# Order of the residual's square on ScalarE, and single instead of paired row sums on TensorE, in a one-layer decoder step

## The chip, the cores and the metric

The kernel runs on one core of a Trainium2 chip. The metric is the device time of one launch in microseconds (us), the median over the runs of a kernel. The kernel is one program in which each engine has its own list of instructions, in the order in which it is written; the engines meet only through semaphores (`wait_ge` waits until a counter is at least a value, `then_inc` raises it when the instruction has completed).

## The reference, cut to what matters

The whole computation is one inference step of a decoder layer for 1024 prompt tokens and 32 sample tokens (1056 in all, width 1024). The change lies in how two of its three residual joints are computed:

```python
def rms_norm(x, g):
    y = xf * lax.rsqrt(jnp.mean(xf * xf, axis=-1, keepdims=True) + RMS_EPS)
    return y * g
...
    merged = jnp.concatenate([att * beta_att, conv * beta_conv], axis=-1)
    h = h + rms_norm(merged @ w_out, n_mix_post)
    h = h + rms_norm(cross_attention(rms_norm(h, n_x_pre), mem_k, mem_v, w_xq, w_xo), n_x_post)
    xf = rms_norm(h, n_ffn_pre)
    f = (jax.nn.silu(xf @ w_gate) * (xf @ w_up)) @ w_down
    h = h + rms_norm(f, n_ffn_post)
```

At a joint the product `y = x @ w` is normed and added to h, and the new h is normed again for the next projection. Beside it the memory's keys and values are projected (`mem @ w_xk`, `mem @ w_xv`), which nothing of the joint needs.

## The kernel before, in words

Activations lie transposed: 128 channels on the partitions, 8 channel blocks (k = 0 to 7), 1056 tokens along the row. The tokens are cut into three chunks of 352; part 0 is chunks 0 and 1 (704 tokens), part 1 is chunk 2 (352 tokens).

A product is made in tiles of 128 output channels. Each operand in full precision is split into a high and a low part (XH and XL for the input, WH and WL for the weights), and a block is three matmuls: WH by XH, WH by XL, WL by XH. A tile over one chunk is 8 blocks, so 24 matmuls of 352 columns. Weights arrive in RAW, ScalarE copies them to WH (`high_at(t)`), and VectorE then subtracts to get WL (`low_at(t)`). There are two WH and two WL buffers, so the WH of tile t can only be written when tile t-2 is done; `high_at` waits for that.

The output projection `out` is computed as two series of 8 tiles: first part 0 of all 8 channel blocks, then part 1. Behind these 16 tiles come 16 tiles of the memory's keys and values, of 256 columns each (`mem_tile`). The steps s = 0 to 23 are the 8 tiles of part 1 and the 16 memory tiles. In their shadow the joint is worked off:

- `take` (ScalarE): square of the tile's result to TA, copy of it to Y. `add_square` (VectorE): adds TA to TB. The sum over channels and the root of part 0 are ready at step 1, of part 1 at step 9.
- `residual(stage, p, k)` (VectorE, lines 1577 and 1580): scales Y by gain and root, and adds it to H. Part 0 in steps 2 to 9, part 1 in steps 12 to 19.
- `h_square(stage, p, k)` (ScalarE, lines 1019 and 1020): waits for `residual` of the same k (`h_new`), writes the square of H over Y, and H times the next norm's gain to XH.
- `input_low` (VectorE, line 1584): XL from H and XH, one step later than the residual of the same k.
- `h_sum(stage, p, k)` (TensorE, line 1854): waits for `h_squared` and sums the square over the channels with a matrix of ones, 4 small matmuls of 88 columns for each chunk.

Every engine has this in one list, step by step. VectorE's list for a step is: residual of k = s-2, input_low of k = s-3, low_at of tile s+2, add_square of tile s. ScalarE's list for a step is: high_at of tile s+2, take of tile s, h_square of k = s-2. In `xo`, the projection behind the cross attention, the same happens in steps s = 0 to 7, with the rest of part 0 (k = 6, 7) and all of part 1 behind it, while TensorE already computes the first two tiles of the FFN's gate (`gate_step`, a block of three matmuls).

The rule that ties the lists together stands in these lines:

```python
def high_at(t):
    act.wait_ge(hi_done, t)
    act.wait_ge(tile_done, t + 1)
    copy(WH[t % 2][:, :, :], RAW[...]).then_inc(hi_done, 1)
def h_square(stage, p, k):
    act.wait_ge(h_new, KT * (2 * stage + p) + k + 1)
def low_at(t):
    dve.wait_ge(hi_done, t + 1)
def tile(t, u, xh, xl, ...):
    pe.wait_ge(split_done, t + 1 + AHEAD_RAW)
```

Of the kernel before, what the change touches and what calls it, by code (L numbers as in the profile page):

```python
# [34 lines left out]
KT = D // P  # L35
# [64 lines left out]
def hymba_step(nc, io):  # L100
    ctx = ExitStack()
    with ctx:
# [138 lines left out]
        def vec(name, i=0):  # L241
            c = VROW[name] + i
            return VECS[:, c:c + 1]
# [109 lines left out]
        S_OUT, S_XO, S_END = range(3)  # L353
# [377 lines left out]
        def _(act):  # L731
            def copy(dst, src, **kw):
                return act.activation(dst, src, ACT.Copy, **kw)  # L733
# [46 lines left out]
            def root(dst, src, s, width=D, eps=EPS):  # L780
                act.activation(dst, src, ACT.Sqrt, scale=1.0 / width, bias=eps).then_inc(s, 1)
# [216 lines left out]
            def high_at(t):  # L998

                act.wait_ge(raw_landed[t // 2 % 2], 32 * (t // 4 + 1))  # L1000
                act.wait_ge(hi_done, t)
                act.wait_ge(tile_done, t + 1)
                copy(WH[t % 2][:, :, :], RAW[t // 2 % 2][:, :, P * (t % 2):P * (t % 2) + P]).then_inc(hi_done, 1)

            def take(name, n):

                p, k = n // KT, n % KT
                act.wait_ge(tile_done, TILE0[name] + n + 1 + AHEAD)
                act.wait_ge(y_added, YN[name] + n)
                act.activation(part3(TA, p), banks(3 * (n % 2), p), ACT.Square).then_inc(y_squared, 1)  # L1010
                copy(part3(Y[:, k, :], p), banks(3 * (n % 2), p)).then_inc(psum_free, 1)

            def y_root_of(stage, p):
                act.wait_ge(y_summed, 2 * (2 * stage + p) + 1)
                root(YR[:, ROWS_OF[p]], PS[:, 6, ROWS_OF[p]], y_root)

            def h_square(stage, p, k):
                act.wait_ge(h_new, KT * (2 * stage + p) + k + 1)
                act.activation(Y[:, k, PART[p]], H[:, k, PART[p]], ACT.Square).then_inc(h_squared, 1)
                act.activation(XH[:, k, PART[p]], H[:, k, PART[p]], ACT.Identity, scale=vec(GAIN_H[stage], k))\  # L1020
                    .then_inc(in_hi, 1)

            def h_root_of(stage, p):
                act.wait_ge(h_summed, 5 * stage + (SUM_A, SUM_B)[p])
                root(HR[:, ROWS_OF[p]], PS[:, 7, ROWS_OF[p]], h_root)

            def root_taken(stage, c, bank):
                act.wait_ge(h_summed, 5 * stage + (ROOT_0, ROOT_1, ROOT_2)[c])
                copy(TB[:, CHUNK * c:CHUNK * c + CHUNK], PS[:, bank, 0:CHUNK]).then_inc(h_root, 1)
# [5 lines left out]
            def mem_taken(t):  # L1035
                act.wait_ge(tile_done, MEM + t + 1 + AHEAD)
                copy((KMT, VMT)[t // KT][:, t % KT, :], PS[:, 3 * (t % 2) + 2, 0:NMEM]).then_inc(psum_free, 1)
# [12 lines left out]
            for s in range(3 * KT):  # L1050
                t = TILE0["out"] + KT + s
                if s in (1, 9):
                    y_root_of(S_OUT, s // 9)
                if s == 11:
                    h_root_of(S_OUT, 0)
                if s == 13:
                    root_taken(S_OUT, 0, 3)
                    root_taken(S_OUT, 1, 4)
                if s == 21:
                    h_root_of(S_OUT, 1)  # L1060
                if s == 23:
                    root_taken(S_OUT, 2, 6)
                high_at(t + 2)
                if s < KT:
                    take("out", KT + s)
                else:
                    mem_taken(s - KT)
                if 2 <= s < 10:
                    h_square(S_OUT, 0, s - 2)
                if 12 <= s < 20:  # L1070
                    h_square(S_OUT, 1, s - 12)
            for n in range(4):
                mem_rows_taken(n)

# [43 lines left out]
            for s in range(KT):  # L1118
                if s == 1:
                    y_root_of(S_XO, 0)  # L1120
                high_at(TILE0["xo"] + KT + s + 2)
                take("xo", KT + s)
                if s >= 2:
                    h_square(S_XO, 0, s - 2)
            for k in (6, 7):
                h_square(S_XO, 0, k)
            y_root_of(S_XO, 1)
# [680 lines left out]
        def _(pe):  # L1808
# [6 lines left out]
            def tile(t, u, xh, xl, kt=KT, chunks=(0, 1, 2), width=CHUNK):  # L1815

                pe.wait_ge(split_done, t + 1 + AHEAD_RAW)
                pe.wait_ge(psum_free, t + 1)
                for c in chunks:
                    cols = slice(width * c, width * c + width)  # L1820
                    out = PS[:, 3 * u + c, 0:width]
                    for k in range(kt):
                        pe.matmul(out, WH[u][:, k, :], xh[:, k, cols], start=(k == 0), stop=False)  # L1823
                        pe.matmul(out, WH[u][:, k, :], xl[:, k, cols], start=False, stop=False)  # L1824
                        mm = pe.matmul(out, WL[u][:, k, :], xh[:, k, cols], start=False, stop=(k == kt - 1))  # L1825
                mm.then_inc(tile_done, 1)
# [22 lines left out]
            def row_sums(src, chunks, bank, start, stop):  # L1849

                for c in chunks:
                    for j in range(4):
                        a = CHUNK * c + Q88 * j
                        x = pe.matmul(PS[32 * j:32 * j + 32, bank, Q88 * c:Q88 * c + Q88], ONES[:, 0:32],
                                      src[:, a:a + Q88], start=start and c == chunks[0], stop=stop,
                                      skip_group_check=True)
                return x
# [8 lines left out]
            def y_sum(name, stage, p):  # L1866
                pe.wait_ge(y_added, YN[name] + KT * (p + 1))
                row_sums(TB, PART_CHUNKS[p], 6, True, True).then_inc(y_summed, 1)

            def y_spread(stage, p):  # L1870
                pe.wait_ge(inverse, INV[stage, p, "y"])
                for n, c in enumerate(PART_CHUNKS[p]):
                    x = row_spread(YR, c, 3 + n if p == 0 else 6)
                x.then_inc(y_summed, 1)

            def h_sum(stage, p, k):
                pe.wait_ge(h_squared, KT * (2 * stage + p) + k + 1)
                x = row_sums(Y[:, k, :], PART_CHUNKS[p], 7, k == 0, k == KT - 1)
                if k == KT - 1:
                    x.then_inc(h_summed, 1)  # L1880
# [456 lines left out]
            for s in range(3 * KT):  # L2337
                if s < KT:
                    tile(t1 + KT + s, s % 2, XH, XL, chunks=(2,))
                else:  # L2340
                    mem_tile(t1 + KT + s, s % 2)
                if s in (0, 8):
                    y_sum("out", S_OUT, s // 8)
                if s in (1, 10):
                    if s == 1:
                        pe.wait_ge(psum_free, t1 + KT + AHEAD)
                    y_spread(S_OUT, s // 10)
                if s in (4, 6, 8, 10):
                    h_sum(S_OUT, 0, s - 4)
                    h_sum(S_OUT, 0, s - 3)  # L2350
                if s == 12:
                    pe.wait_ge(y_scaled, KT)
                    h_spread(S_OUT, 0, 3)
                    h_spread(S_OUT, 1, 4)
                if s in (14, 16, 18, 20):
                    h_sum(S_OUT, 1, s - 14)
                    h_sum(S_OUT, 1, s - 13)
                if s == 22:
                    pe.wait_ge(y_scaled, 2 * KT)
                    h_spread(S_OUT, 2, 6)  # L2360
# [111 lines left out]
            for s in range(KT):  # L2472
                tile(t1 + KT + s, s % 2, XH, XL, chunks=(2,))
                if s == 0:
                    y_sum("xo", S_XO, 0)
                if s == 1:
                    pe.wait_ge(psum_free, t1 + KT + AHEAD)
                    y_spread(S_XO, 0)
                if s in (4, 6):
                    h_sum(S_XO, 0, s - 4)  # L2480
                    h_sum(S_XO, 0, s - 3)

            t1 = TILE0["g0"]
# [14 lines left out]
                if k == 3:  # L2498
                    y_sum("xo", S_XO, 1)
            y_spread(S_XO, 1)  # L2500
            for k in range(4, KT):
                h_sum(S_XO, 0, k)
            pe.wait_ge(split_done, t1 + 2 + AHEAD_RAW)
            pe.wait_ge(psum_free, t1 + 2)
# [6 lines left out]
            for k in range(KT):  # L2511
                input_of("ffn", 1)(k)
                x = gate_step(0, 2, k)
                if k % 2:
                    h_sum(S_XO, 1, k - 1)
                    h_sum(S_XO, 1, k)
            x.then_inc(tile_done, 1)
            pe.wait_ge(h_root, 5 * S_XO + ROOT_1)
            for k in range(KT):
# [78 lines left out]
```

## Time and profile before

| | |
|---|---|
| median of 3 runs | 1883.4 us (1881.49 to 1884.18) |
| the profiled execution | 1881.49 us |
| its span | 1879.9 us |
| TensorE busy | 1789.7 us, 95% |
| VectorE busy | 940.0 us, 50% |
| ScalarE busy | 548.8 us, 29% |
| mean granted TensorE clock | 0.981 of full speed |

The profile's page gives the whole execution; every view in it can also be read for a stretch. In a timeline row the first number is the start in us, the second how long the instruction took (for consecutive ones of one kind, the group), then engine, line and operation, what is written and read, and its shape. In brackets stands how long the engine had been idle before it, and which instruction ended that. PE is TensorE, DVE is VectorE, ACT is ScalarE. Matmuls overlap in their pipeline, so one shows 0.32 us although the next starts 0.16 us later.

### The profile page before, as it was taken

The numbers are of one execution on the slowest core, as the hardware profiler recorded it, in microseconds if no ns is written. First come the engines' busy times: TensorE is split into PE (matmuls) and PEld (weight loads), VectorE is DVE, ScalarE is ACT, GpSimd is POOL, SyncE is SP. The second block draws the span as 40 slices with busy tenths as digits, with TensorE's granted clock in tenths as the row PEclk, the third lists the DMA queues.
The fourth block names the chain that finished last, engine by engine and source line by source line (L and its number), as shares of the span: only waits on it lengthen the run. The fifth ranks groups of instructions, "written<-read, shape, count | busy, mean of one in ns | idle before, by whom it ended". The sixth has DMA issues, their size and how long they took to land.

```text
span 1879.9 us, 33059 instructions
## 1 busy us (share of the span) xinstructions
PE 1789.7 (95%) x13461; PEld 1653.0 (88%) x13461; DVE 940.0 (50%) x1245; ACT 548.8 (29%) x993; POOL 91.7 (5%) x138
## 2 busy tenths in 40 slices
PE   7999998999988999998999999999999999999996
PEld 6999995665557999996789899999999999999995
DVE  6327887886665487222343853332233332233456
ACT  6202115776656266004332621110000000000133
POOL 2100001001220000001000000000000000000001
PEclk9999999999998999998999999999999999999997
DMA  5421217766794334135302411111111111111322
GB/s 175 130 68 59 66 67 226 218 190 197 256 305 176 116 113 158 68 112 178 137 25 76 161 59 51 57 47 45 45 45 45 45 45 45 45 45 39 135 75 92
DMA packets 149374, 199.06 MB, mean 106 GB/s; under 512 B 8105, under 2 KB 110715, under 8 KB 148872
## 3 DMA queue, kind: packets, MB, share of 16 engines
q1 hardware_dynamic: 134318, 133.00, 23.2%
q0 software_dynamic: 14944, 64.53, 9.7%
q8 instruction: 76, 1.25, 0.3%
q14 instruction: 34, 0.28, 0.0%
q10 hardware_dynamic: 2, 0.00, 0.0%
HBM read 177.19 MB, written 20.74 MB: 105 GB/s over the span
## 4 chain that ended last, share of the span: by engine, by line
PE 85%; DVE 7%; ACT 5%; issue 2%; DMA 0%; SPq 0%; POOLq 0%; POOL 0%; DVEq 0%; ACTq 0%
PE PS L1823 20%; PE PS L1824 20%; PE PS L1825 20%; PE PS L1813 8%; PE PS L2099 2%; PE PS L2075 2%; PE PS L2053 2%; PE PS L2378 2%; PE PS L2136 1%; PE PS L2399 1%; DVE WL L1550 1%; PE PS L2275 1%; PE PS L1862 1%; PE PS L2276 1%; PE PS L2277 1%
## 5 line engine op out<-in xcount | busy, mean ns | idle before, releaser
L1823 PE MATMUL PS<-XH,WH 128*128 128x352 f32 x1984 | 643.9, 325 | 2.1 <-DVE TA L1730 2.1
L1824 PE MATMUL PS<-XL,WH 128*128 128x352 f32 x1984 | 637.5, 321 | 0.0
L1825 PE MATMUL PS<-XH,WL 128*128 128x352 f32 x1984 | 637.0, 321 | 0.0
L1196 DVE CAST WH<-RAW 128x1024 fp32r<-128x1024 f32 x112 | 78.8, 704 | 633.8 <-PE PS L1825 612.0
L1823 PEld LDWEIGHTS PS<-XH,WH 128*128 128x128 f32 x1984 | 373.6, 188 | 3.2 <-DVE TA L1730 2.3
L1824 PEld LDWEIGHTS PS<-XL,WH 128*128 128x128 f32 x1984 | 374.2, 189 | 0.0
L1825 PEld LDWEIGHTS PS<-XH,WL 128*128 128x128 f32 x1984 | 373.2, 188 | 0.0
L1310 DVE SCALAR_TENSOR_TENSOR CY<-GP,DW,CY 128x1024 f32<-128x1024 f32 x124 | 158.7, 1280 | 1.0 <-DVE CY L1313 1.0
L1823 PE MATMUL PS<-HH,WH 128*128 128x352 f32 x468 | 153.1, 327 | 2.9 <-DVE Y L1769 2.9
L1824 PE MATMUL PS<-HL,WH 128*128 128x352 f32 x468 | 151.6, 324 | 0.0
L1825 PE MATMUL PS<-HH,WL 128*128 128x352 f32 x468 | 151.5, 324 | 0.0
L1198 DVE TENSOR_TENSOR WL<-RAW,WH 128x1024 fp32r<-128x1024 f32 x112 | 137.3, 1226 | 3.8
L1142 ACT ACTIVATE TA<-TA 128x1056 f32<-128x1056 f32 x22 | 23.9, 1088 | 363.3 <-DVE TA L1730 363.3
L733 ACT ACTIVATE HH<-TA 128x1056 f32 x22 | 23.9, 1088 | 251.9 <-DVE TA L1736 251.9
L1823 PEld LDWEIGHTS PS<-HH,WH 128*128 128x128 f32 x468 | 89.2, 191 | 3.8 <-DVE WL L1550 3.2
L1824 PEld LDWEIGHTS PS<-HL,WH 128*128 128x128 f32 x468 | 89.3, 191 | 0.0
L1825 PEld LDWEIGHTS PS<-HH,WL 128*128 128x128 f32 x468 | 89.0, 190 | 0.0
L1813 PE MATMUL PS<-IDENT,PG 128*128 128x128 f32 x512 | 82.2, 284 | 4.9 <-ACT KTS L733 2.6
L733 ACT ACTIVATE KTS<-PS 128x512 f32<-128x512 f32 x128 | 75.7, 601 | 35.7 <-PE PS L1813 35.3
L1813 PEld LDWEIGHTS PS<-IDENT,PG 128*128 128x128 f32 x512 | 56.6, 142 | 25.2 <-issue 19.5
L1550 DVE TENSOR_TENSOR WL<-RAW,WH 128x1024 fp32r<-128x1024 f32 x38 | 46.4, 1221 | 30.1 <-ACT WH L733 29.8
L2099 PE MATMUL PS<-KTS,QZB 128*32 128x128 f32 x1024 | 54.5, 286 | 2.2 <-DVE SD L1485 2.0
(342 smaller groups left out, 2298.8 us busy)
## 6 DMA issues: line engine op xcount, KB each, us to landing
PG<-in_cache_k SPq DMA_DIRECT2D x128, 256.0 KB, 2.9
PG<-in_cache_v SPq DMA_DIRECT2D x64, 256.0 KB, 4.2
PG<-in_cache_v POOLq DMA_DIRECT2D x64, 256.0 KB, 4.3
RAW<-in_w_gate SPq DMA_DIRECT2D x22, 512.0 KB, 4.0
RAW<-in_w_up SPq DMA_DIRECT2D x22, 512.0 KB, 5.2
RAW<-in_w_in SPq DMA_DIRECT2D x20, 512.0 KB, 6.3
RAW<-in_w_out SPq DMA_DIRECT2D x16, 512.0 KB, 4.8
RAW<-in_w_xo SPq DMA_DIRECT2D x16, 512.0 KB, 4.3
```

The source lines that it names most:

```text
L733: return act.activation(dst, src, ACT.Copy, **kw)
L1196: dve.tensor_copy(WH[v % 2][:, :, :], raw).then_inc(hi_done, 1)
L1198: dve.tensor_tensor(WL[v % 2][:, :, :], raw, WH[v % 2][:, :, :].bitcast(F32), ALU.subtract)\
L1310: dve.scalar_tensor_tensor(out=CY[:, c, 0:TP], in0=GP[:, c, ds(j, TP)], scalar=w, in1=CY[:, c, 0:TP], op0=ALU.mult, op1=ALU.add).then_inc( ...
L1550: dve.tensor_tensor(WL[t % 2][:, :, :], RAW[t // 2 % 2][:, :, P * (t % 2):P * (t % 2) + P], WH[t % 2][:, :, :].bitcast(F32), ALU.subtract) ...
L1813: return pe.transpose(dst, src, IDENT[0:k, 0:k])
L1823: pe.matmul(out, WH[u][:, k, :], xh[:, k, cols], start=(k == 0), stop=False)
L1824: pe.matmul(out, WH[u][:, k, :], xl[:, k, cols], start=False, stop=False)
L1825: mm = pe.matmul(out, WL[u][:, k, :], xh[:, k, cols], start=False, stop=(k == kt - 1))
L2053: x = pe.matmul(PS[:, 2 * m + a // 512, 0:w], QK[rows, NH + h, P * qb:P * qb + P], QK[rows, h, a:a + w], start=True, stop=True)
L2075: x = pe.matmul(PS[:, 4, 0:P], WT[:, k, :], VTOK[:, k, P * h:P * h + P], start=(k == 0), stop=(k == qb))
L2099: x = pe.matmul(PS[32 * h:32 * h + 32, 5, P * j4:P * j4 + P], QZB[:, own:own + 32], KTS[n % 3][:, P * h:P * h + P], start=(n % PAGES == 0) ...
```

## The change

Three things change, and nothing is computed differently.

1. ScalarE, stage `out`: `h_square` of part 0 and part 1 stands ahead of `high_at` and `take` of its step, no longer behind them.
2. ScalarE, stage `xo`: the same for part 0 in steps 2 to 7.
3. TensorE: `h_sum` is issued once in each step for one k (steps 3 to 10 and 13 to 20 of `out`, 3 to 7 of `xo`, and after every block of the gate tile), no longer for two k in every second step.

```diff
--- before.py
+++ after.py
@@ -1051,11 +1051,15 @@
                 t = TILE0["out"] + KT + s
                 if s in (1, 9):
                     y_root_of(S_OUT, s // 9)
+                if 2 <= s < 10:
+                    h_square(S_OUT, 0, s - 2)
                 if s == 11:
                     h_root_of(S_OUT, 0)
                 if s == 13:
                     root_taken(S_OUT, 0, 3)
                     root_taken(S_OUT, 1, 4)
+                if 12 <= s < 20:
+                    h_square(S_OUT, 1, s - 12)
                 if s == 21:
                     h_root_of(S_OUT, 1)
                 if s == 23:
@@ -1065,10 +1069,6 @@
                     take("out", KT + s)
                 else:
                     mem_taken(s - KT)
-                if 2 <= s < 10:
-                    h_square(S_OUT, 0, s - 2)
-                if 12 <= s < 20:
-                    h_square(S_OUT, 1, s - 12)
             for n in range(4):
                 mem_rows_taken(n)
 
@@ -1118,10 +1118,10 @@
             for s in range(KT):
                 if s == 1:
                     y_root_of(S_XO, 0)
+                if s >= 2:
+                    h_square(S_XO, 0, s - 2)
                 high_at(TILE0["xo"] + KT + s + 2)
                 take("xo", KT + s)
-                if s >= 2:
-                    h_square(S_XO, 0, s - 2)
             for k in (6, 7):
                 h_square(S_XO, 0, k)
             y_root_of(S_XO, 1)
@@ -2345,15 +2345,13 @@
                     if s == 1:
                         pe.wait_ge(psum_free, t1 + KT + AHEAD)
                     y_spread(S_OUT, s // 10)
-                if s in (4, 6, 8, 10):
-                    h_sum(S_OUT, 0, s - 4)
+                if 3 <= s < 11:
                     h_sum(S_OUT, 0, s - 3)
                 if s == 12:
                     pe.wait_ge(y_scaled, KT)
                     h_spread(S_OUT, 0, 3)
                     h_spread(S_OUT, 1, 4)
-                if s in (14, 16, 18, 20):
-                    h_sum(S_OUT, 1, s - 14)
+                if 13 <= s < 21:
                     h_sum(S_OUT, 1, s - 13)
                 if s == 22:
                     pe.wait_ge(y_scaled, 2 * KT)
@@ -2476,8 +2474,7 @@
                 if s == 1:
                     pe.wait_ge(psum_free, t1 + KT + AHEAD)
                     y_spread(S_XO, 0)
-                if s in (4, 6):
-                    h_sum(S_XO, 0, s - 4)
+                if s >= 3:
                     h_sum(S_XO, 0, s - 3)
 
             t1 = TILE0["g0"]
@@ -2498,7 +2495,7 @@
                 if k == 3:
                     y_sum("xo", S_XO, 1)
             y_spread(S_XO, 1)
-            for k in range(4, KT):
+            for k in range(5, KT):
                 h_sum(S_XO, 0, k)
             pe.wait_ge(split_done, t1 + 2 + AHEAD_RAW)
             pe.wait_ge(psum_free, t1 + 2)
@@ -2511,9 +2508,7 @@
             for k in range(KT):
                 input_of("ffn", 1)(k)
                 x = gate_step(0, 2, k)
-                if k % 2:
-                    h_sum(S_XO, 1, k - 1)
-                    h_sum(S_XO, 1, k)
+                h_sum(S_XO, 1, k)
             x.then_inc(tile_done, 1)
             pe.wait_ge(h_root, 5 * S_XO + ROOT_1)
             for k in range(KT):
```

On ScalarE, steps 3 and 4 of `out` and the step before; WH is a weight tile's high part, TA and Y from PS are `take`, Y from H and XH from H are `h_square`. Before:

```order
L733 ACTIVATE WH_58<-RAW_56 128x1024
L1010 ACTIVATE TA<-PS 128x352
L733 ACTIVATE Y<-PS 128x352
L1019 ACTIVATE Y<-H 128x704
L1020 ACTIVATE XH<-H,VECS 128x704
L733 ACTIVATE WH_59<-RAW_56 128x1024
L1010 ACTIVATE TA<-PS 128x352
L733 ACTIVATE Y<-PS 128x352
```

The same place now:

```order
L1019 ACTIVATE Y<-H 128x704
L1020 ACTIVATE XH<-H,VECS 128x704
L733 ACTIVATE WH_58<-RAW_56 128x1024
L1010 ACTIVATE TA<-PS 128x352
L733 ACTIVATE Y<-PS 128x352
L1019 ACTIVATE Y<-H 128x704
L1020 ACTIVATE XH<-H,VECS 128x704
L733 ACTIVATE WH_59<-RAW_56 128x1024
```

The pair from H now stands directly ahead of the weight copy of its own step.

On TensorE, the gate tile over chunk 2 behind `xo`; L2488 to L2490 (now L2485 to L2487) are a block of the gate, L1854 is `h_sum`. Before:

```order
L2488 MATMUL PS<-XH,WH_58 128x352
L2489 MATMUL PS<-XL,WH_58 128x352
L2490 MATMUL PS<-XH,WL_60 128x352
L2488 MATMUL PS<-XH,WH_58 128x352
L2489 MATMUL PS<-XL,WH_58 128x352
L2490 MATMUL PS<-XH,WL_60 128x352
L1854 MATMUL PS<-Y,ONES 32x88 x8
```

The same place now:

```order
L2485 MATMUL PS<-XH,WH_58 128x352
L2486 MATMUL PS<-XL,WH_58 128x352
L2487 MATMUL PS<-XH,WL_60 128x352
L1854 MATMUL PS<-Y,ONES 32x88 x4
L2485 MATMUL PS<-XH,WH_58 128x352
L2486 MATMUL PS<-XL,WH_58 128x352
L2487 MATMUL PS<-XH,WL_60 128x352
L1854 MATMUL PS<-Y,ONES 32x88 x4
```

Each group of eight small matmuls has become two of four, one behind each block. The lists of VectorE and of the DMA queues are the same.

## Rows read from the trace of the kernel before

**Rows 1.** The page: share of each engine that was busy.
```profile
PE 1789.7 (95%) x13461; PEld 1653.0 (88%) x13461; DVE 940.0 (50%) x1245; ACT 548.8 (29%) x993; POOL 91.7 (5%) x138
```

**Rows 2.** Busy time by stretch: stretch, PE, PEld, DVE, ACT, POOL, clock, DMA, GB/s.
```profile
680.00:700.00 20.00, 19.81 (x218) 18.78 (x217) 19.83 (x25) 15.72 (x25) 0.00 (x0) 1.00 0.36 113
```

**Rows 3.** Timeline of VectorE, stage out, steps 2 to 9 (start, us, instruction).
```profile
675.86 1.23 DVE L1550 TENSOR_TENSOR WL<-RAW,WH 128x1024 fp32r<-128x1024 f32 x1 [2.99 <-ACT WH L733]
...
692.74 1.22 DVE L1550 TENSOR_TENSOR WL<-RAW,WH 128x1024 fp32r<-128x1024 f32 x1
...
694.31 0.94 DVE L1577 SCALAR_TENSOR_TENSOR Y<-Y,VECS,PS 128x704 f32<-128x704 f32 x1
695.28 0.89 DVE L1580 TENSOR_TENSOR H<-H,Y 128x704 f32<-128x704 f32 x1
696.09 0.94 DVE L1584 SCALAR_TENSOR_TENSOR XL<-H,VECS,XH 128x704 fp32r<-128x704 f32 x1
696.95 1.22 DVE L1550 TENSOR_TENSOR WL<-RAW,WH 128x1024 fp32r<-128x1024 f32 x1
...
705.47 1.22 DVE L1550 TENSOR_TENSOR WL<-RAW,WH 128x1024 fp32r<-128x1024 f32 x1
```

**Rows 4.** Timeline of ScalarE, the same stage.
```profile
674.76 1.06 ACT L733 ACTIVATE WH<-RAW 128x1024 fp32r<-128x1024 f32 x1 [4.67 <-PE PS L1825]
...
697.37 0.79 ACT L1019 ACTIVATE Y<-H 128x704 f32<-128x704 f32 x1
...
698.83 1.05 ACT L733 ACTIVATE WH<-RAW 128x1024 fp32r<-128x1024 f32 x1
...
700.42 0.80 ACT L1019 ACTIVATE Y<-H 128x704 f32<-128x704 f32 x1 [0.27 <-DVE H L1580]
```

**Rows 5.** Timeline of VectorE, stage out, steps 12 to 19.
```profile
714.34 1.22 DVE L1550 TENSOR_TENSOR WL<-RAW,WH 128x1024 fp32r<-128x1024 f32 x1 [0.60 <-ACT WH L733]
715.48 0.57 DVE L1577 SCALAR_TENSOR_TENSOR Y<-Y,VECS,PS 128x352 f32<-128x352 f32 x1
716.09 0.52 DVE L1580 TENSOR_TENSOR H<-H,Y 128x352 f32<-128x352 f32 x1
...
738.14 1.23 DVE L1550 TENSOR_TENSOR WL<-RAW,WH 128x1024 fp32r<-128x1024 f32 x1 [0.73 <-ACT WH L733]
```

**Rows 6.** Timeline of ScalarE, step 12: h_square's first, what follows its second.
```profile
714.47 0.49 ACT L1019 ACTIVATE Y<-H 128x352 f32<-128x352 f32 x1
...
715.34 0.81 ACT L733 ACTIVATE TB<-PS 128x352 f32<-128x352 f32 x2
```

**Rows 7.** Timeline of TensorE: small row sums between tiles.
```profile
663.69 0.51 PE L1854 MATMUL PS<-TB,ONES 128*32 128x88 f32 x16
...
681.95 0.32 PE L1825 MATMUL PS<-XH,WL 128*128 128x352 f32 x1
682.20 0.81 PE L1854 MATMUL PS<-Y,ONES 128*32 128x88 f32 x32
...
683.21 0.32 PE L1824 MATMUL PS<-XL,WH 128*128 128x352 f32 x1
...
683.53 0.32 PE L1823 MATMUL PS<-XH,WH 128*128 128x352 f32 x1
...
1068.70 0.36 PE L1854 MATMUL PS<-TB,ONES 128*32 128x88 f32 x8
```

**Rows 8.** Timeline of VectorE, stage xo, the low parts of steps 2 and 7.
```profile
1044.94 1.23 DVE L1550 TENSOR_TENSOR WL<-RAW,WH 128x1024 fp32r<-128x1024 f32 x1 [3.03 <-ACT WH L733]
...
1066.11 1.23 DVE L1550 TENSOR_TENSOR WL<-RAW,WH 128x1024 fp32r<-128x1024 f32 x1
```

**Rows 9.** Waits of TensorE, 1020 to 1120 us: us in total, times, longest.
```profile
PE PS L2488 <- DVE XL L1584: 2.3, 3, 1.4
```

**Rows 10.** Busy time by stretch behind the cross attention, columns as in rows 2.
```profile
960.00:964.00 4.00, 1.09 (x10) 0.90 (x9) 1.66 (x2) 1.55 (x2) 0.00 (x0) 0.98 0.00 0
964.00:968.00 4.00, 3.03 (x10) 3.06 (x11) 4.00 (x4) 4.00 (x5) 0.00 (x0) 0.50 0.00 0
```

## The prediction

> **What bounds the kernel now.** I read the page first, then the busy time by stretch, then the timeline of each engine in the two stages that the change touches. TensorE is busy 95% of the span [rows 1], so a loss counts wherever it makes TensorE wait. In the touched stretch the picture is another: from 680 to 700 us VectorE is busy 19.83 of 20 us beside a TensorE of 19.81 [rows 2]. Two engines are full at once. The reader is to see in rows 3 that VectorE goes round without a gap: WL at 692.74, (TB), Y at 694.31, H at 695.28, XL at 696.09, the next WL at 696.95. That is 4.21 us a step. TensorE needs nearly the same: 24 matmuls at 0.16 us (683.21 to 683.53 holds two, [rows 7]) are 3.8 us, and half a pair of row sums. So nothing in these steps has slack for a longer round, and ScalarE, the engine whose order is changed, is the only one with time to spare (15.72 of 20 us, [rows 2]).
>
> **What the change does to the round.** `h_square` waits for H of VectorE's residual in the same step. Before, it stood last in ScalarE's step, so nothing of that step hung on it. Now the weight copy WH of tile s+2 is queued behind it, then `take` of tile s; VectorE's next subtraction (WL) waits for WH, its residual of the next k is queued behind WL, and `h_square` of the next k waits for that. This closes a circle over two engines in which everything runs in series. The case is not one late start but a longer period, and a lead that TensorE has is used up by it.
>
> **Part 0, the length of the circle.** From WL to the start of H: 695.28 - 692.74 = 2.54 (this holds TB and Y). H takes 0.89 [rows 3]. H to the square: WL at 696.95 + 2.54 + 0.89 = 700.38, and the square that waited for it starts at 700.42, so 0.04. The square to the weight copy queued directly behind the pair: 698.83 - 697.37 = 1.46 [rows 4]. WH to WL where VectorE waited for it: 675.86 - 674.76 = 1.10 [rows 3, 4]. Sum 2.54 + 0.89 + 0.04 + 1.46 + 1.10 = 6.03 us. VectorE's XL lies beside it and ends 1.7 us after H's start, so it costs nothing. TB needs `take`'s square, which now stands behind WH; it is ready about 1.4 us after WH starts, and VectorE asks for it 1.10 + 1.14 = 2.2 us after (1.14 is what the next instruction takes to start behind a WL, 715.48 - 714.34, [rows 5]). Also hidden.
>
> Stage `out`: the WL of step 2 is set by the end of tile 2 and stays. From there to the WL of step 9 are seven rounds: before 705.47 - 675.86 = 29.6 us [rows 3], now 7 x 6.03 = 42.2. **+12.6 us.**
>
> Stage `xo`: WL of step 2 to WL of step 7 are five rounds: before 1066.11 - 1044.94 = 21.2 [rows 8], now 30.2. **+9.0 us.** Here nothing can be given back, because the end of this stage hangs on VectorE already: TensorE waits three times, 2.3 us in all, for its XL before the gate [rows 9].
>
> **Part 1 of out, steps 12 to 19.** The pieces are half as long. WL to Y 1.14, Y to H 0.61, H 0.52 [rows 5], to the square 0.04, square to what is queued behind the pair 715.34 - 714.47 = 0.87 [rows 6], WH to WL 1.10. Sum 4.28 us. Before, TensorE set the pace: 738.14 - 714.34 = 23.8 us for seven steps, 3.4 each [rows 5]. Now 7 x 4.28 = 30.0. **+6.2 us.** The two transitions (steps 10 to 12, and 20 to 23 where TensorE works off its tiles again) have no row that prices them: into part 1 the first pair delays a WH by about 1 us, behind it TensorE loses less than before because its next tiles' weights are ready. I take 0, bounded by -1 and +1.
>
> **Single row sums.** A pair over part 0 costs TensorE 683.21 - 681.95 = 1.26 less two slots of 0.16, so 0.94, of which 0.81 is the sums and 0.13 the change between kinds of matmul. One sum alone, the size of the 0.51 row, is then 0.64; two singles 1.28, so 0.17 more a step. For part 1 a single is 0.36 + 0.13 = 0.49 and a pair 0.51 + 0.13 = 0.64: two singles cost 0.34 more [rows 7]. In the lengthened rounds all of this is hidden: TensorE has 3.8 + 0.64 = 4.4 us of work in a round of 6.03. In the gate tile behind `xo` nothing hides it: four pairs become eight singles, 8 x 0.49 - 4 x 0.64 = **+1.4 us**. One sum (k = 4) moves from behind the gate tile's row roots into step 7, where TensorE waits: 0.81 - 0.51 = **-0.3 us**. If the rounds were not longer, all singles would show: 4 x 0.34 (`out`, part 0) + 4 x 0.34 (part 1) + about 1.3 in `xo` (five singles 3.2 against two pairs 1.9) + 1.4 - 0.3 = 5.1 us.
>
> **The clock.** TensorE will stand still about 1.6 us in each of the twelve longer rounds, and longer at the end of `xo`. The trace shows what can follow: in 960 to 964 us it was busy 1.09 of 4 us, and in the next 4 us the granted clock was 0.50, its lower level of 1.2 GHz [rows 10]. A tile of 3.8 us that falls into such a stretch takes up to 3.8 us longer, but its result is only wanted a round later, so the circle hides most of it; a drop that reaches into the dense gate tiles costs half its length. I add 1 us, with 0 and 6 as bounds. The Trainium skill (TensorE: Matmul & The Clock Gate, Part 1: The HAM clock gate) says that the gated clock is the default state and that activity releases it; the rows at 960 us agree, and by that rule the looser rounds could be held at the lower level, which is rival B.
>
> **Sum.** 12.6 + 9.0 + 6.2 + 1.4 - 0.3 + 1 = 29.9 us. On the profiled execution's 1881.5 us (span 1879.9 and 1.6 around it) that gives 1911.4. This execution was the fastest of the three; their median is 1.9 higher, so 1913.3. I take 1913.
>
> **Rivals.**
> A, the forecast: the circle above, 1913, its own range 1908 to 1919.
> B, the clock falls and stays down in the part 0 rounds. At 1.2 GHz a round is TensorE's: 2 x 3.8 and about 1 for the sum, 8.6 us against 4.23, so 12 rounds cost 52 us instead of 21.6. That is 1944; with a third of the rounds so, 1923. For it: idle 1.6 us in every round. Against: it is still working 4.4 of 6.03 us, and the one row I rest on had it idle nearly 3 of 4 us.
> C, the wait is absorbed: VectorE's residual runs ahead of ScalarE, and `h_square` finds H ready. Then only the row sums cost, 5.1 us: 1888. For it: ScalarE has 4 us in 20 free. Against: in 696.95 to 696.95 + 3.43 VectorE finishes H just after the tile's end already, and ScalarE at 700.42 did wait for it [rows 4].
> D, not slower: as C, and the switches between kinds of matmul hide in TensorE's waits for VectorE, while the gate's inputs come no later. The place is the XH that VectorE waits for; the price is the 0.3 us saved behind `xo`. It decides from the point where H is ready 1.5 us before a tile ends, so that pair and weight copy both fit ahead of VectorE's WL. 1883. Against: VectorE has 0.17 us free in 20 [rows 2], so it can't get that far ahead.
>
> **How the numbers follow.** A 0.86, B 0.07, C 0.04, D 0.03. Range 1905 to 1921: it holds A with its unknown costs (transitions, clock, about 1.5 us of spread between runs) and the mild end of B. What can be told from no change is 0.2%, 3.8 us. C at 1888 still counts as slower by 0.24%, though on the edge; half of it and D are within. Faster needs D with a lucky saving. Faster 0.01, same 0.04, slower 0.95.
>
> **What would show it.** In the profile of the changed kernel VectorE's WL rows in steps 3 to 9 of `out` and 3 to 7 of `xo` should stand 6.0 us apart, each with some 1.8 us idle ended by ScalarE's WH; in steps 13 to 19, 4.3 us apart. Nearly every ScalarE square of H should show idle time ended by VectorE's H, about 2.9 us in part 0. TensorE should show idle time of 1.3 to 1.6 us ahead of each tile, released by WL. The gate tile over chunk 2 should be 1.4 us longer. Stage `out` should end 19 us later than now, and the FFN start 29 us later. I am wrong if the WL rows still stand 4.2 us apart (C or D), or if they stand at 8 us or more with a granted clock of 0.5 (B).

## The result, and the profile after

The changed kernel takes 1913.2 us (median of 4 runs, 1904.3 to 1914.3) against 1883.3 us before (4 runs, 1881.5 to 1884.2). The ratio is 1.0153, with a 95% interval of 1.0137 to 1.0169: slower by 1.5%. It rests on more runs than the two medians do: over all 25 runs of the changed kernel the median is 1912.5 us. The profiled execution took 1911.5 us.

The page of the changed kernel, its span and the busy time of each engine:

```profile
span 1910.0 us, 33059 instructions
...
PE 1799.2 (94%) x13461; PEld 1657.0 (87%) x13461; DVE 940.7 (49%) x1245; ACT 548.6 (29%) x993; POOL 91.6 (5%) x138
```

Against [rows 1] no engine has more instructions, and VectorE and ScalarE are busy for as long as before within 1 us. TensorE's busy time is 9.5 us longer at the same count, all of it in the two touched stages. Its sums of the square are busy 13.8 us in place of 10.4, since each group has a fixed part, and part of its matmuls ran at a lower clock. The other 20.6 us of the longer span are waiting time. Where it arose is in VectorE's timeline of stage `out` (start, us, instruction; in brackets the idle time before it and what ended it), the rows that answer to [rows 3]:

```profile
674.41 1.23 DVE L1550 TENSOR_TENSOR WL<-RAW,WH 128x1024 fp32r<-128x1024 f32 x1 [2.98 <-ACT WH L733]
...
682.02 0.94 DVE L1577 SCALAR_TENSOR_TENSOR Y<-Y,VECS,PS 128x704 f32<-128x704 f32 x1
682.99 0.90 DVE L1580 TENSOR_TENSOR H<-H,Y 128x704 f32<-128x704 f32 x1
...
686.47 1.23 DVE L1550 TENSOR_TENSOR WL<-RAW,WH 128x1024 fp32r<-128x1024 f32 x1 [1.72 <-ACT WH L733]
...
692.49 1.23 DVE L1550 TENSOR_TENSOR WL<-RAW,WH 128x1024 fp32r<-128x1024 f32 x1 [1.72 <-ACT WH L733]
...
716.67 1.23 DVE L1550 TENSOR_TENSOR WL<-RAW,WH 128x1024 fp32r<-128x1024 f32 x1 [1.71 <-ACT WH L733]
```

The same instructions in the same order take as long as before, but WL now comes 6.02 us after WL (686.47 to 692.49), with a gap of 1.72 us ahead of it that ScalarE's WH ends. ScalarE's timeline of the same round answers to [rows 4]:

```profile
683.92 0.80 ACT L1019 ACTIVATE Y<-H 128x704 f32<-128x704 f32 x1 [2.81 <-DVE H L1580]
684.62 0.87 ACT L1020 ACTIVATE XH<-H,VECS 128x704 fp32r<-128x704 f32 x1
685.39 1.04 ACT L733 ACTIVATE WH<-RAW 128x1024 fp32r<-128x1024 f32 x1
```

Here the circle can be followed from row to row. H of VectorE ends at 683.89 (682.99 + 0.90); the square that was waiting for it starts at 683.92, WH starts 1.47 us after that, and WL 1.08 us after WH. So ScalarE waits 2.81 us for VectorE, and VectorE then 1.72 us for ScalarE, in every round. TensorE, for its part, waits for WL, from the tile of step 6 on (until then it lives on the lead that it had):

```profile
687.75 0.43 PE L1823 MATMUL PS<-XH,WH 128*128 128x352 f32 x1 [1.38 <-DVE WL L1550]
```

In part 1 and in `xo` the rows that answer to [rows 5] and [rows 8] are these, the WL of steps 12 and 19, and of steps 2 and 7 of `xo`:

```profile
726.55 1.22 DVE L1550 TENSOR_TENSOR WL<-RAW,WH 128x1024 fp32r<-128x1024 f32 x1 [1.99 <-ACT WH L733]
...
756.43 1.23 DVE L1550 TENSOR_TENSOR WL<-RAW,WH 128x1024 fp32r<-128x1024 f32 x1 [1.50 <-ACT WH L733]
...
1060.60 1.23 DVE L1550 TENSOR_TENSOR WL<-RAW,WH 128x1024 fp32r<-128x1024 f32 x1 [2.98 <-ACT WH L733]
...
1090.73 1.23 DVE L1550 TENSOR_TENSOR WL<-RAW,WH 128x1024 fp32r<-128x1024 f32 x1 [1.71 <-ACT WH L733]
```

That makes, in the profiled executions:

| stretch | before | after | more | forecast |
|---|---|---|---|---|
| out, part 0, WL of step 2 to 9 (7 rounds) | 29.61 | 42.26 | 12.7 | 12.6 |
| out, part 1, WL of step 12 to 19 (7 rounds) | 23.80 | 29.88 | 6.1 | 6.2 |
| between them, WL of step 9 to 12 | 8.87 | 9.88 | 1.0 | 0 |
| behind them, WL of step 19 to 23 | 13.03 | 12.27 | -0.8 | 0 |
| xo, WL of step 2 to 7 (5 rounds) | 21.17 | 30.13 | 9.0 | 9.0 |
| gate tile over chunk 2 | 8.38 | 9.75 | 1.4 | 1.4 |
| sums behind the gate's row roots | 1.35 | 1.05 | -0.3 | -0.3 |

The two transitions of stage `out`, which the prediction put at 0 with bounds of -1 and +1, are 1.0 us longer and 0.8 us shorter, 0.2 together. From its WL of step 2 to that of step 23 the stage takes 94.29 us for 75.31 before, 19.0 more. (The gate tile goes from its first matmul behind a group of row spreads, line 1862, to the next such group: 1087.71 to 1096.09 us before, 1113.24 to 1122.99 after.)

### The profile page after: what moved, and what is told of

It is laid out like the page before. It is cut to its first block, busy times and chain, and to the rows that moved or that the text cites. A ratio compares the mean times of both kernels' runs of the same rounds, so it can differ in the third digit from the quotient of the medians.

```text
span 1910.0 us, 33059 instructions
## 1 busy us (share of the span) xinstructions
PE 1799.2 (94%) x13461; PEld 1657.0 (87%) x13461; DVE 940.7 (49%) x1245; ACT 548.6 (29%) x993; POOL 91.6 (5%) x138
## 4 chain that ended last, share of the span: by engine, by line
PE 53%; DVE 5%; ACT 2%; issue 2%; POOLq 0%; POOL 0%; DVEq 0%; ACTq 0%
PE PS L1823 15%; PE PS L1824 15%; PE PS L1825 15%; PE PS L1813 2%; PE PS L2376 2%; PE PS L2397 1%; DVE WL L1550 1%; ACT WH L733 1%; PE PS L1837 1%; PE PS L1838 1%; PE PS L1839 1%; PE PS L1862 1%; DVE H L1580 1%; DVE Y L1577 1%; DVE HST L1778 0%
```

## The experiments

Nine kernels were run, each beside the kernel before on the same chip, with its own median of before. The theory is the circle: WL, (TB), Y, H on VectorE, then square, XH, WH on ScalarE, and WL again. Its rivals are that the pair (square and XH of one k) costs by the time that it takes ahead of the weight copy, waited for or not, and that the single row sums cost much.

**The two halves of the change apart.** `act_only` has the new order of ScalarE and the old pairs on TensorE; `sums_only` is its complement. Its edit against the kernel before, in part 0 of `out` (the other places as in the change):

```diff
-                if s in (4, 6, 8, 10):
-                    h_sum(S_OUT, 0, s - 4)
+                if 3 <= s < 11:
                     h_sum(S_OUT, 0, s - 3)
```

> ScalarE's new order alone, TensorE's row sums in pairs as before. Theory (a circle over VectorE and ScalarE sets the pace of the steps): WL rows 6.03 us apart in part 0 and 4.28 us in part 1 as in the changed kernel; only the gate tile's 1.4 us of single sums go away and 0.3 us comes back, so 1912 us. Rival (the single sums cost much, each makes TensorE change between kinds of matmul): 1900 us or less.

Measured: 1911.0 us, ratio 1.0153 (1.0137 to 1.0168). WL rows are 6.02 us apart in part 0 and 4.27 in part 1. Against its own before (1882.7) that is 28.3 us. All of the loss that can be told is ScalarE's order: the single sums' 1.1 us (1.4 - 0.3) is less than the interval can show.

> TensorE's single row sums alone, ScalarE in its old order. Theory: in stages where TensorE is full each single costs half a pair's change between matmuls more, 0.17 us in part 0 and 0.17 us in part 1; together 5.1 us, so 1888.4 us against 1883.3, and no wait for WL in the steps. Rival: the sums fit into waits and cost nothing, 1883 us, or cost much, 1895 us.

Measured: 1887.6 us, ratio 1.0023 (1.0013 to 1.0034), against 1888.4 expected. VectorE's timeline, two WL in the part of `out` in which TensorE's lead is used up:

```profile
694.03 1.23 DVE L1550 TENSOR_TENSOR WL<-RAW,WH 128x1024 fp32r<-128x1024 f32 x1
...
698.48 1.23 DVE L1550 TENSOR_TENSOR WL<-RAW,WH 128x1024 fp32r<-128x1024 f32 x1
```

They are 4.45 us apart, which is 3.8 us of tile and 0.64 of a single sum. The rows put the singles' price at 4.0 us: 2.4 from the WL of step 2 to that of step 23 of `out`, 0.5 in the five rounds of `xo` and 1.1 behind them. The forecast of 5.1 had 1.3 for `xo`'s steps. By theory the two halves need not add up, since in the long rounds TensorE has time for its singles; the times (28 and 5 us alone, 30 together) differ by less than their intervals.

**The wait, or the work ahead of the copy?** `one_step_later` leaves the pair where the change put it, but takes the k of the step before. Against the changed kernel, in part 0 of `out`:

```diff
-                if 2 <= s < 10:
-                    h_square(S_OUT, 0, s - 2)
+                if 3 <= s < 11:
+                    h_square(S_OUT, 0, s - 3)
```

(And so in part 1 and in `xo`, where k = 5 joins 6 and 7 behind the loop; row sums in pairs.)

> The square pair stands ahead of the weight copy as in the changed kernel, but for the k of the step before (s-3, not s-2), whose residual is already done. Row sums in pairs. Theory (the wait for the same step's residual closes the circle): ScalarE does the pair while the tile still runs, WH starts at the tile's end as before, WL rows 4.2 us apart, 1884 us (1881 to 1887). Rival (it is the 1.46 us that the pair takes ahead of the weight copy, waited for or not): WL rows 5 us apart or more, 1895 us or more.

Measured: 1885.1 us, ratio 1.0005 (0.9995 to 1.0016). ScalarE's timeline, one round:

```profile
684.99 0.79 ACT L1019 ACTIVATE Y<-H 128x704 f32<-128x704 f32 x1
...
688.15 1.06 ACT L733 ACTIVATE WH<-RAW 128x1024 fp32r<-128x1024 f32 x1 [1.60 <-PE PS L1825]
```

The pair stands ahead of WH and doesn't wait: its H was there. WH then waits for TensorE's tile, and WL rows are 4.22 us apart. But this kernel says less than it seems to. A pair at the head of a step is the same as one at the end of the step before, and one step later it has the same k: ScalarE's list is that of the kernel before again, but for two places in `out` (at steps 9 and 13 a root's instruction now stands ahead of the pair, no longer behind it). So it confirms the kernel before, and is no new test of the rival of occupancy. The rows of the kernel before are the test. There, too, the pair stands directly ahead of a weight copy:

```profile
684.73 0.88 ACT L1020 ACTIVATE XH<-H,VECS 128x704 fp32r<-128x704 f32 x1
687.15 1.06 ACT L733 ACTIVATE WH<-RAW 128x1024 fp32r<-128x1024 f32 x1 [1.54 <-PE PS L1825]
```

Round by round the change leaves ScalarE's cycle WH, take, pair as it was, and only hands the pair its k one step earlier. ScalarE does the same work in a round of 4.22 us before and of 6.02 us now, in which it stands idle for 2.81. What cost 28 us is the one step of lag that the change took away; the rival of occupancy falls.

**Shortening the circle by one member.** `square_only_ahead` splits the pair (against the kernel before, in `xo`; `out` the same way):

```diff
+                if s >= 2:
+                    only_square(S_XO, 0, s - 2)
                 high_at(TILE0["xo"] + KT + s + 2)
                 take("xo", KT + s)
                 if s >= 2:
-                    h_square(S_XO, 0, s - 2)
+                    only_gain(S_XO, 0, s - 2)
```

> Only the square (line of h_squared) stands ahead of the weight copy; the gain to XH stays behind take. Row sums in pairs. Theory: the circle loses exactly XH, 0.77 us in part 0 and 0.48 in part 1: WL rows 5.26 us apart in part 0 (12 rounds, +1.03 each) and 3.80 in part 1 (7 rounds, +0.4 each), together 15 us, 1898 us. Rival (ScalarE's occupancy): half of the loss at best, from 0.7 us ahead of WH in 20 steps, or less.

Measured: 1898.3 us, ratio 1.0083 (1.0068 to 1.0099); 1898 was expected. VectorE's timeline:

```profile
679.85 1.23 DVE L1562 TENSOR_TENSOR WL<-RAW,WH 128x1024 fp32r<-128x1024 f32 x1 [0.94 <-ACT WH L733]
...
685.10 1.23 DVE L1562 TENSOR_TENSOR WL<-RAW,WH 128x1024 fp32r<-128x1024 f32 x1 [0.94 <-ACT WH L733]
```

The rounds are 5.25 us. Taking XH (0.77 us) out of the circle shortens the round by 0.77 us, and in part 1, where XH takes 0.48, from 4.27 to 3.79. That is what the sum of the circle's members gives. The total alone would not have told the theory from its rival, as 15.6 us is about half of the loss too; the rounds do.

**The three places one by one.** Each has the ScalarE part of the change in one place only (`out` part 0, `out` part 1, `xo`); the edits are the pieces of the change.

> ScalarE's new order in stage out for part 0 only (8 pairs), all else as before. Theory: seven rounds of 6.03 for 4.23 us, +12.6 us, 1896 us.

Measured: 1894.2 us, ratio 1.0055 (1.0039 to 1.0070), 10.5 us over its own before (12.6 was expected; the interval reaches from 7.3 to 13.2). The rounds are 6.02 us, as forecast.

> ScalarE's new order in stage out for part 1 only (8 pairs of half the size). Theory: seven rounds of 4.28 for 3.40 us, +6.2 us, 1889.5 us.

Measured: 1888.7 us, ratio 1.0029 (1.0017 to 1.0041), 5.0 us where 6.2 was expected. The rounds are 4.27 us.

> ScalarE's new order in stage xo only (6 pairs). Theory: five rounds of 6.03 for 4.23 us, +9.0 us, and up to 2 us from a lower clock behind it, 1892 to 1894 us. The three parts alone should add up to the loss of all three together.

Measured: 1892.7 us, ratio 1.0048 (1.0033 to 1.0064), 9.0 us. The rounds are 6.02 us. Together the three add up to 1.32%, where all at once (`act_only`) cost 1.53%; each figure has an interval of 0.12 to 0.16% to either side, so the two agree. In the rows the rounds agree to 0.01 us.

**Behind the copy, ahead of take.** `behind_copy` keeps the same-step k and moves the pair one place down from the change's, behind the weight copy. Against the kernel before, in `xo`:

```diff
                 high_at(TILE0["xo"] + KT + s + 2)
+                if s >= 2:
+                    h_square(S_XO, 0, s - 2)
                 take("xo", KT + s)
-                if s >= 2:
-                    h_square(S_XO, 0, s - 2)
```

> The pair stands behind the weight copy, ahead of take, of its own step (s-2). Row sums in pairs. Theory: WH is free of the wait, and another circle closes, over take: H to square 0.04, square 0.69, XH 0.77, square of the tile 0.45, 0.04, TB 0.43, Y 0.98, H 0.89: 4.29 us, hardly over the 4.23 us of before, so 1884 us (to 1886). Rival (any wait of ScalarE for H ahead of take costs as much as one ahead of WH): 1905 us or more.

Measured: 1883.6 us, ratio 1.0006 (0.9995 to 1.0017). VectorE's timeline shows the other circle:

```profile
682.93 1.22 DVE L1550 TENSOR_TENSOR WL<-RAW,WH 128x1024 fp32r<-128x1024 f32 x1
...
687.22 1.22 DVE L1550 TENSOR_TENSOR WL<-RAW,WH 128x1024 fp32r<-128x1024 f32 x1
```

Rounds of 4.29 us, the sum that was worked out before the run. In part 0 of `out` ScalarE still waits for H in every step but the first (0.20 to 1.07 us). From the WL of step 2 to that of step 9 it takes 1.3 us longer than before, and from step 2 to 7 of `xo` 0.9 us, which the interval can't tell from nothing. In part 1 of `out` it doesn't wait at all. A wait for the same step isn't dear by itself; it is dear when the circle that it closes is longer than what the engines need anyway.

**Fewer, larger groups of sums.** The singles cost; do groups of four gain? Against the kernel before, in part 0 of `out`:

```diff
-                if s in (4, 6, 8, 10):
-                    h_sum(S_OUT, 0, s - 4)
-                    h_sum(S_OUT, 0, s - 3)
+                if s in (6, 10):
+                    for k in range(s - 6, s - 2):
+                        h_sum(S_OUT, 0, k)
```

> The opposite of the change on TensorE: ScalarE as before, row sums four k at a time (steps 6, 10, 16, 20 of out, 6 of xo, blocks 3 and 7 of the gate tile). A pair takes 0.81 us and one 0.51 in part 0, so a second sum behind the first adds 0.30 and each group has 0.21 and the 0.13 of the change; a four is 1.54 against two pairs' 1.88. Part 1: 0.94 against 1.28. Theory: 0.34 us less for each of four groups in TensorE's stretches (out part 1, gate tile), 1.4 us, and at most 0.1 us each in part 0 where VectorE needs 4.21 us a step anyway: 1881.5 to 1882 us against 1883.3. Rival: no gain, since the four come later and something waits: 1883 to 1885 us.

Measured: 1882.9 us, ratio 0.9991 (0.9978 to 1.0003). TensorE's timeline:

```profile
689.22 1.42 PE L1854 MATMUL PS<-Y,ONES 128*32 128x88 f32 x64
...
726.15 0.81 PE L1854 MATMUL PS<-Y,ONES 128*32 128x88 f32 x32
```

A four takes 1.42 us (1.41 was the estimate) and in part 1 0.81. The forecast gain of 1.4 to 1.8 us lies within the interval, and so does no gain. In the rows the gate tile is 0.7 us shorter, as two groups of sums fewer should make it. But stage `out` gains nothing: from the WL of step 2 to that of step 23 it takes 75.31 us in both kernels. Part 1 saves time, but the four of step 10 stands where TensorE sets the pace, and two of its sums stood before in step 8, where VectorE sets the pace: from step 9 to 12 it takes 9.47 us for 8.87. No kernel here is shown to beat the one before.

## Why the prediction was right, and where it missed

- **The bound.** Confirmed: the part 0 steps had no slack on VectorE. In `sums_in_fours` TensorE has no sum of the square before step 6, and the rounds are 4.22 us all the same.
- **The circle, 6.03 and 4.28 us.** Measured 6.02 and 4.27. That it lengthens the period, and is not one late start, is shown by the even spacing of the WL rows and by the two variants that take a member out of it (5.25 us) or lead it another way (4.29 us). This term carried 27.8 of the 29.9 us that were forecast, and the rows have 27.7.
- **Single sums.** 1.4 and -0.3 us came as worked out; the price of 5.1 us for rival C was measured on its own as 4.3 us in the ratio (0.23% of 1883) and 4.0 in the rows. Rival C as a whole fell, since H isn't ready in time.
- **The clock.** 1 us was added. In `xo` from the row spread of step 1 to the FFN's first wait for the gate's result it took 11.2 us longer (1037.84 to 1101.12 before, 1053.55 to 1128.02 after), against 9.0 + 1.4 - 0.3 = 10.1 from the rows. The remaining 1.1 us goes with a fall of the granted clock to its lower level just there (columns as in [rows 2]):

```profile
1096.00:1100.00 4.00, 3.34 (x11) 2.87 (x11) 3.23 (x4) 1.78 (x3) 0.88 (x1) 0.50 0.58 190
```

  Just before, TensorE had stood idle 2.35 us ahead of the sum of TB (at 1092.44) and 1.22 us ahead of the next blocks. The other kernels bear it out. From the WL of step 7 to the FFN's first wait it takes 35.0 us in the three with paired sums whose clock stayed at 1.00 there (the kernel before, `out_part0`, `out_part1`), and 36.1 in `sums_only`, which is the singles' 1.1. Where the clock fell it takes longer: 36.3 in `act_only` and `xo_part0`, 37.0 in `behind_copy`, 37.3 in the full change (`sums_in_fours`, whose gate tile is 0.7 us shorter, has 35.1). So the term was of the right size. But the fall is not the change's alone: in `one_step_later`, with ScalarE's list in `xo` as before, the clock fell too, and it took 35.8. In the long rounds the clock mostly held; it fell once in part 0 of `out`, about 706 to 710 us. In `act_only` it fell twice there (about 687 to 690 and 704 to 707 us), and the rounds stayed 6.02 us: as the prediction had it, the circle hides a slower tile. Rival B is out, since it wanted rounds of 8.6 us.
- **A missed detail, TensorE's idle time.** I forecast 1.3 to 1.6 us ahead of every tile. The tiles of steps 2 to 5 show none, since TensorE was using up its lead, and in part 1 they show it only from 736 us on, with 0.76 to 0.85. In step 8 TensorE also waits 3.32 us for TB, because the sum of part 1 stands in its list ahead of the next tile:

```profile
706.25 0.52 PE L1854 MATMUL PS<-TB,ONES 128*32 128x88 f32 x8 [3.32 <-DVE TB L1559]
```

  I had not priced this wait. It cost nothing that the rows show: the WL of the next steps still come 6.02 and 6.11 us apart, since nothing in the circle hangs on that tile.
- **A missed step, the start of the FFN.** I said 29 us later; it is 26.9 (its first wait for the gate is at 1101.12 us before and 1128.02 after). The touched stages did their part, 19.0 us in `out` and 11.2 in `xo`. But in these two executions stage `out` was reached 1.4 us earlier and the cross attention between the stages took 1.8 us less, in code that is the same. The last 3.2 us then came in the FFN, where the clock was low at 1128 to 1132 us, and later in other places than before. These pieces sum to zero here, and nothing shows them to be the change's.
- **The sum.** 29.9 us forecast, 29.9 between the medians, 30.1 between the spans. That agreement is partly luck: runs of one kernel spread over several us (1904.3 to 1914.3 here), the ratio over all runs stands for 28.8 us, and the transitions' 1.0 and -0.8 cancelled.

## What to carry to other kernels

When a step of one engine is moved ahead of another, follow the waits round until they come back to the engine where they began: if they close a circle within one step of the loop, the loop's period is the sum of the circle's members, however idle the engines are. Then compare that sum with what the fullest engine needs in a step; close to it the wait costs next to nothing (4.29 against 4.22 us), well above it every round pays (6.02). One step of lag between producer and consumer opens the circle; the kernel before had it. And when a step is moved to the head of the loop's body, ask first whether its place in the cycle has changed at all, or only the index that it works on.

## What the runs showed of the hardware

A wait that is released costs little beyond the producer's end: VectorE's H to ScalarE's square took 0.03 us. A group of row sums on TensorE has a fixed part: 0.51 us for one, 0.81 for two, 1.42 for four over part 0, so 0.3 for each sum, 0.2 for the group, and 0.13 more until the next tile's matmuls run at their pace. What I had not expected is how far the identical code ahead of the change varies from run to run: the first weight copy of the joint (VectorE's WL of step 0) starts between 660.5 and 666.0 us in the profiled kernels, 5.5 us apart, which is more than some of the effects looked for. What sets this was not tried.
